# Kept gate and gate loaded ahead; first gate sweep directly behind the gather; residual and shared second product in the sixth group

## The chip, the cores and the metric

One core of one Trainium2 chip runs the whole program. The metric is the device time of one execution in microseconds (us), as the median of several.

## What is computed

Two transformer layers over 256 tokens of width 1024, in 4-byte floats. Layer 0 mixes tokens with sliding-window and sparse attention, layer 1 with latent attention. Both end in a mixture of 64 experts of width 256, of which each token takes 6, and one shared expert; this is the part that the change touches:

```python
h = jax.nn.silu(xb @ w_gate[e]) * (xb @ w_up[e])     # routed, per expert e
...
x = _layer_norm(DEEPNORM_ALPHA * x + h, ln_mix_g[layer], ln_mix_b[layer])
f = _moe(x, router_w[layer], router_bias[layer], expert_w_gate[layer], expert_w_up[layer],
         expert_w_down[layer], shared_w_gate[layer], shared_w_up[layer], shared_w_down[layer])
x = _layer_norm(DEEPNORM_ALPHA * x + f, ln_ffn_g[layer], ln_ffn_b[layer])
```

`f` is the sum of the routed experts' outputs by their gates and the shared expert's output. DEEPNORM_ALPHA is the square root of 2.

## The kernel before

Each engine's program is written out by hand with semaphores between them. The tokens are two chunks of 128 (`tc`); `x_rows` (`xn`, seen as `xrow`) holds them by rows, and `xhi` and `xlo` hold the same values in two fp32r parts, laid out by column chunk (`p t c q`, the column being `q * 8 + c`).

The experts are taken in 8 groups of 8 (`groups`), a group in four pairs j, so 32 pairs in all, numbered p here. Per group, `pe_gather` picks the tokens of the group's experts with one-hot products of `xhi` and `xlo` (c = 0 to 7 through three banks of PSUM), ScalarE and VectorE copy the results into `xg` (`x_gathered`), and `pe_slots` fetches the gates and token numbers, which `gates_in` copies on VectorE. Per pair, `pe_gate_up` makes the product with both experts' gate matrices (m = 0, the gate sweep), then with both up matrices (m = 1, the up sweep); `pe_turn` transposes the gated result; `pe_down` makes the product with the down matrices into PSUM. ScalarE's `y_high` and VectorE's `y_low` split that into two fp32r parts in `lnp`, and `pe_combine` adds them to the sums `ACC` during the next pair.

The weights stream through a ring of four slots, so two pairs. A slot holds gate, up and down of one expert, 1024 KB each. SP's queue issues each load: `refill` waits until PE has finished a pair's gate sweep, up sweep and down product, and behind each of these it issues the same part of the experts two pairs on. Slots 0 to 3 are loaded ahead of the mixture. One expert more, 23 (`KEPT`), is loaded ahead into `keep`, a part of the space of the output projection's weights; the refill that would bring it is left out, and pair 11 reads `keep`. Ahead of the first refill, SP's queue waits for the shared expert's first product (`sgu_pe`), issues the load of the shared down matrix into `xt`, and reads the number of groups from VectorE (`groups_dve`).

Around the groups in `pe_experts` the order is: gather 0, slots 0, the transposes of the shared expert's product (`pe_shared_turns`), then the gate sweep of pair 0. In pair 2 of group 0 PE adds the residual (`pe_residual`: ALPHA times the identity by `xrow`, 4-byte floats), in pair 2 of group 2 the shared expert's second product (`pe_shared_down`). The layer norm behind the mixture (`normed`) reads ACC. `lnp` holds the mix norm's gain and bias until that norm is done.

Of the kernel before, what the change touches and what calls it, by code (L numbers as in the profile page):

```python
# [8 lines left out]
F32R = mybir.dt.float32r  # L9
# [6 lines left out]
P = 128  # L16
# [44 lines left out]
SHARED_DOWN = 2  # L61
KEPT_ROUND = SHARED_DOWN * 2 + 1
KEPT = KEPT_ROUND * 4 + 3

# [11 lines left out]
def constants():  # L76
# [36 lines left out]
    ln_mix_in=32, ln_ffn_in=32, wout_in=16, shared_in=32, shdown_in=16, keep_gu_in=32, keep_dn_in=16, router_in=32, moec_in=16, qk_pe=6, qk_act=6, score_pe=12,  # L113
    max_dve=24, exp_act=12, ptr_pe=12, ptr_act=12, pv_pe=12, o_dve=4, norm_dve=12, out_pe=4, lnmix_dve=2, lnffn_dve=2,
    logit_pe=1, sig_act=1, gate_dve=1, sel_dve=1, sgu_pe=2, ssilu_act=2, sh_dve=2, sht_pe=1, sht_act=2,
    rank_pe=1, rank_dve=1, blank_pool=1, table_dve=1, groups_dve=1, acc_pe=3, alpha_dve=1, tail_pe=1, tailhi_act=2, taillo_dve=2, xt_pe=8, xt_act=6, xt_dve=2)
# [16 lines left out]
def bass_hybrid_block(nc, x, w_in0, sinks, pe_k, ck1, ck2, pe_v, cv1, cv2, w_out0, w_in1, q_norm,  # L133
# [3 lines left out]
    with ctx:  # L137
# [34 lines left out]
        keep = wbig[:, 0:SLOT]  # L172
        wout = v(wbig, c=KC, d=D)
# [90 lines left out]
        alpha_ident = tmp[:, 512:512 + P]  # L264
# [95 lines left out]
        def expert_gate(sp, L, k, e):  # L360
            sp.dma_start(slot[k][:, 0:KC * DE], one(e_gate, L, e).rearrange("(p c) f -> p (c f)", c=KC))\
              .then_inc(sem[f"ga{k // 2}_in{L}"], 16)
# [21 lines left out]
        def refills(sp, L):  # L384

            n_rounds = pass_groups(sp) * (GP // NPAIR)

            def refill(i, kept=None):
                for j in range(NPAIR):
                    mine = [k for k in (2 * j, 2 * j + 1) if k != kept]  # L390
                    sp.wait_ge(sem[f"gu_pe{L}"], (i * NPAIR + j) * 4 + 2)
                    for k in mine:
# [41 lines left out]
        def _(sp):  # L434
# [32 lines left out]
            for k in range(3):  # L467
                load_expert(sp, 0, k, k)
            mixture_loads(sp, 0)
# [17 lines left out]
            load_expert(sp, 1, 2, 2)  # L487
# [278 lines left out]
        def pe_residual(pe, tc):  # L766

            for half in range(2):
                pe.matmul(ACC[tc][:, half * 512:(half + 1) * 512], alpha_ident,
                          xrow[:, tc, half * 512:(half + 1) * 512], start=False, stop=False)  # L770

        def groups(eng, L, group):


            group(0, False, False)
            eng.wait_ge(sem["groups_dve"], L + 1)
            n_groups = pass_groups(eng)
            with eng.Fori(1, SHARED_DOWN) as i:
                group(i, False, False)
            group(SHARED_DOWN, False, False)  # L780
            with eng.Fori(SHARED_DOWN + 1, n_groups - 1) as i:
                group(i, False, True)
            group(n_groups - 1, True, True)
            return n_groups

        def shared_step(i, j, step):

            return isinstance(i, int) and i == step and j == 2
# [39 lines left out]
        def kept(i, j):  # L828

            return isinstance(i, int) and i == SHARED_DOWN and j == GP - 1  # L830

# [4 lines left out]
        def pe_gate_up(pe, L, i, j, beyond):  # L836
# [6 lines left out]
            there = (turn + 1) * 32 - 16 * missing(i, j, beyond)  # L843
            pe.wait_ge(sem[f"ga{j % NPAIR}_in{L}"], there)
# [9 lines left out]
            for m in range(2):  # L854
                if m:
                    pe.wait_ge(sem[f"up{j % NPAIR}_in{L}"], there)
                    pe.wait_ge(sem[f"gates_dve{L}"], i + 1)
                for c in range(KC):
                    if first:
                        pe.wait_ge(sem[f"{'xg_dve' if c % 2 else 'xg_act'}{L}"], c // 2 + 1)  # L860
                    for e in range(2):
                        mm = pe.matmul(BANK[2 + m][CAP * e:CAP * e + CAP, 0:DE], xg[:, c, 2 * j + e, :],  # L862
                                       expert(stored[e])[0][:, c, m, :], start=c == 0, stop=c == KC - 1)
# [419 lines left out]
        def act_moe(act, L):  # L1283
# [257 lines left out]
        def _(dve):  # L1541
# [57 lines left out]
            def normed(tc, part):  # L1599
# [6 lines left out]
                mark(V.tensor_scalar(var[:, 0:1], mv[:, 1:2], LN_EPS, None, ALU.add), "var_dve")  # L1606
# [139 lines left out]
            def routing(L):  # L1746
# [39 lines left out]
                for tc in range(TC):  # L1786
                    ins = V.tensor_scalar(gate[:, tc, :], gate[:, tc, :], gsum[:, tc:tc + 1], ROUTED_SCALE, ALU.mult, ALU.mult)
# [3 lines left out]
            def moe(L):  # L1791

                def shared_gated(tc):

                    dve.wait_ge(sem["ssilu_act"], TC * L + tc + 1)
                    mark(V.tensor_tensor(ssg[tc], ssg[tc], SHARED_BANK[tc][:, DE:2 * DE], ALU.mult), "sh_dve")
# [77 lines left out]
                V.tensor_scalar(alpha_ident, ident, ALPHA, None, ALU.mult).then_inc(sem["alpha_dve"], 1)  # L1874
# [245 lines left out]
```

## Time and profile before

| | us |
|---|---|
| median of 3 executions | 1253.11 (1250.57 to 1255.08) |
| the profiled execution, its own time | 1252.95 |
| its span, first to last instruction | 1251.0 |
| PE busy | 1185.6 (95%) |
| VectorE, ScalarE busy | 363.4 (29%), 257.6 (21%) |
| bytes moved, mean rate | 444.55 MB, 355 GB/s |

The profile comes from one execution. PE is TensorE, DVE is VectorE, ACT is ScalarE, SPq is the queue that SP issues transfers from. L862 is line 862 of the kernel: the gate and up sweeps; L885 is the down product, L763 the shared second product, L769 the residual, L810 the gather, L823 the slots, L754 the shared transposes. A product of 4-byte floats stands in the trace as two instructions, so "x16" are eight of them. The chain of waits is the work that ended last, followed back from the last instruction.

### The profile page before, as it was taken

The page shows a single profiled execution, that of the slowest core. Times are in us where ns is not written, and L with a number is a line of the kernel's source. Part 1 is how long each engine was busy: PE and PEld are TensorE (multiplying, and loading weights), DVE is VectorE, ACT ScalarE, POOL GpSimd, SP SyncE. Part 2 cuts the span into 40 slices and gives each one's busy share as a digit, 9 for nine tenths or more (in the row PEclk, how much of TensorE's full clock was granted, in tenths as well). Part 3 has the DMA queues.
Part 4 walks back from the last instruction along what each step waited for, and adds up shares of the span by engine and source line. Part 5 has one row for each costly group of instructions (what it writes and reads, how often), then busy time and mean ns, then how long its engine had stood idle before and what let it go on. Part 6 is the DMA issues. An engine that isn't in the chain of part 4 may idle for free.

```text
span 1251.0 us, 20352 instructions
## 1 busy us (share of the span) xinstructions
PE 1185.6 (95%) x8235; PEld 675.6 (54%) x8235; DVE 363.4 (29%) x746; ACT 257.6 (21%) x548; POOL 12.1 (1%) x22
## 2 busy tenths in 40 slices
PE   8999899999999998989889999999999999999995
PEld 4555455655556564646445656555546556554542
DVE  0576651212112121212133457121212122121213
ACT  1333321111112111111114532111112111111110
POOL 0000000000000000000000000000000000000000
PEclk9999999999999999999989999999999999999998
DMA  9645459999999999999991537899999999999995
GB/s 348 158 153 218 186 200 419 419 418 419 416 399 419 422 420 420 422 420 419 421 409 62 202 123 290 343 419 419 418 420 400 419 421 420 420 421 420 420 419 232
DMA packets 68810, 444.55 MB, mean 355 GB/s; under 512 B 7696, under 2 KB 12176, under 8 KB 18448
## 3 DMA queue, kind: packets, MB, share of 16 engines
q1 hardware_dynamic: 68752, 443.71, 87.1%
q8 instruction: 45, 0.74, 0.2%
q14 instruction: 13, 0.11, 0.0%
HBM read 442.63 MB, written 1.05 MB: 355 GB/s over the span
## 4 chain that ended last, share of the span: by engine, by line
PE 70%; DMA 25%; DVE 3%; issue 1%; ACT 1%; SPq 0%; POOL 0%; DVEq 0%
PE psum L862 26%; DMA ring<-in_expert_w_up 25%; PE psum L885 11%; PE psum L997 4%; PE psum L696 3%; PE psum L927 3%; PE psum L810 3%; PE psum L588 2%; PE psum L1140 2%; PE psum L732 2%; PE psum L710 1%; PE psum L898 1%; PE psum L641 1%; PE psum L763 1%; PE psum L631 1%; PE psum L651 1%
## 5 line engine op out<-in xcount | busy, mean ns | idle before, releaser
L862 PE MATMUL psum<-ring,arena 128*64 128x256 f32 x4032 | 457.8, 380 | 29.8 <-DMA ring<-in_expert_w_up 17.7
L862 PEld LDWEIGHTS psum<-ring,arena 128*64 128x64 f32 x4032 | 298.0, 137 | 206.3 <-issue 28.1
L885 PE MATMUL psum<-ring,room 128*64 128x512 f32 x1008 | 233.8, 598 | 0.9 <-ACT room L1329 0.9
L1849 DVE TENSOR_TENSOR y_low<-psum,y_high 128x1024 fp32r<-128x1024 f32 x62 | 75.9, 1225 | 361.3 <-ACT y_high L1307 361.3
L885 PEld LDWEIGHTS psum<-ring,room 128*64 128x64 f32 x1008 | 69.3, 136 | 132.6 <-issue 111.4
L1840 DVE SCALAR_TENSOR_TENSOR room<-room,arena,psum 128x256 f32<-128x256 f32 x64 | 30.7, 480 | 342.0 <-PE psum L862 342.0
L1307 ACT CAST y_high<-psum 128x1024 fp32r<-128x1024 f32 x62 | 62.8, 1013 | 242.0 <-PE psum L885 242.0
L1329 ACT COPY room<-psum 128x256 f32<-128x256 f32 x64 | 23.9, 373 | 268.5 <-PE psum L898 268.5
L810 PE MATMUL psum<-onehot,x_high 128*128 128x256 f32 x256 | 66.0, 298 | 0.0
L810 PE MATMUL psum<-onehot,x_low 128*128 128x256 f32 x256 | 62.9, 283 | 0.0
L927 PE MATMUL psum<-y_high,spread 32*128 32x512 f32 x496 | 62.8, 496 | 0.0
L1322 ACT ACTIVATE room<-psum 128x256 f32<-128x256 f32 x64 | 24.6, 384 | 172.1 <-PE psum L862 172.1
L997 PE MATMUL psum<-ring,room 128*128 128x512 f32 x128 | 56.9, 596 | 0.0
L1300 ACT COPY arena<-psum 128x512 f32<-128x512 f32 x64 | 37.6, 587 | 77.7 <-PE psum L810 77.5
L810 PEld LDWEIGHTS psum<-onehot,x_high 128*128 128x128 f32 x256 | 48.2, 188 | 6.4 <-issue 5.9
L927 PE MATMUL psum<-y_low,spread 32*128 32x512 f32 x496 | 49.8, 390 | 0.0
L1830 DVE COPY arena<-psum 128x512 f32<-128x512 f32 x64 | 44.3, 692 | 19.0 <-PE psum L810 18.7
L810 PEld LDWEIGHTS psum<-onehot,x_low 128*128 128x128 f32 x256 | 48.5, 189 | 0.5 <-issue 0.5
L927 PEld LDWEIGHTS psum<-y_high,spread 32*128 32x128 f32 x496 | 23.7, 181 | 30.6 <-issue 30.4
L997 PEld LDWEIGHTS psum<-ring,room 128*128 128x128 f32 x128 | 23.8, 192 | 27.3 <-issue 26.8
L898 PE MATMUL psum<-cst,room 128*128 128x128 f32 x128 | 28.0, 300 | 3.1 <-DVE room L1840 1.9
L696 PE MATMUL psum<-room,ring 128*128 128x512 f32 x64 | 29.2, 598 | 1.4 <-DVE ring L1672 0.9
(245 smaller groups left out, 883.9 us busy)
## 6 DMA issues: line engine op xcount, KB each, us to landing
ring<-in_expert_w_gate SPq DMA_DIRECT2D x126, 1024.0 KB, 15.8
ring<-in_expert_w_up SPq DMA_DIRECT2D x126, 1024.0 KB, 17.5
ring<-in_expert_w_down SPq DMA_DIRECT2D x126, 1024.0 KB, 15.1
ring<-in_swa_nsa_w_in SPq DMA_DIRECT2D x2, 2096.0 KB, 17.7
ring<-in_swa_nsa_w_in SPq DMA_DIRECT2D x8, 512.0 KB, 8.2
room<-in_swa_nsa_w_out SPq DMA_DIRECT2D x2, 2048.0 KB, 7.8
room<-in_mla_w_out SPq DMA_DIRECT2D x1, 4096.0 KB, 25.0
ring<-in_mla_w_in SPq DMA_DIRECT2D x1, 2688.0 KB, 18.5
```

The costliest lines, as they stand in the source:

```text
L696: mm = pe.matmul(OUT[L][tc][:, half * 512:(half + 1) * 512], attot[L][:, c + KC - n, tc * P:(tc + 1) * P], wout[:, c, half * 512:(half + 1 ...
L810: mm = pe.matmul(got[:, :, tc, :], part[:, tc, c, :], onehot[:, tc, :, tc, :], start=part is xhi, stop=part is xlo)
L862: mm = pe.matmul(BANK[2 + m][CAP * e:CAP * e + CAP, 0:DE], xg[:, c, 2 * j + e, :], expert(stored[e])[0][:, c, m, :], start=c == 0, stop=c ...
L885: mm = pe.matmul(PS[0][CAP * e:CAP * e + CAP, half * 512:(half + 1) * 512], ht[:, c, CAP * e:CAP * e + CAP], expert(stored[e])[1][:, c, ha ...
L898: mm = pe.transpose(BANK[2][:, DE + c * P:DE + (c + 1) * P], hh[:, c, :], ident)
L927: mm = pe.matmul(ACC[tc][:, half * 512:(half + 1) * 512], spread[rows, j, tc * P:(tc + 1) * P], part[rows, half * 512:(half + 1) * 512], s ...
L997: return pe.matmul(part_bank(n, tc), xcol[:, c, tc * P:(tc + 1) * P], win0[:, c, n * 512:(n + 1) * 512], start=c == 0, stop=c == KC - 1)
L1300: nc.scalar.copy(xg[:, c, :, :], v(BANK[c % 3], e=GE, s=CAP)).then_inc(sem[f"xg_act{L}"], 1)
L1307: nc.scalar.copy(yhi, PS[0][:, :]).then_inc(sem[f"ya_act{L}"], 1)
L1830: V.tensor_copy(xg[:, c, :, :], v(BANK[c % 3], e=GE, s=CAP)).then_inc(sem[f"xg_dve{L}"], 1)
L1840: V.scalar_tensor_tensor(hh, byc(sg), gslot[:, j, 0:1], byc(BANK[3][:, 0:DE]), ALU.mult, ALU.mult).then_inc(sem[f"h_dve{L}"], 1)
L1849: V.tensor_tensor(ylo, PS[0][:, :], yhi.bitcast(F32), ALU.subtract).then_inc(sem[f"yd_dve{L}"], 1)
```

## The change

An additional gate matrix is kept, expert 22's, in `x_rows` once nothing reads the rows there any more. Slot 2 gets expert 6's gate from the start (`load_ahead`), and expert 2's own gate goes to `lnp` when the mix norm is done; the first refill then leaves gate 6 out. `y_high` of pair 0, which overwrites `lnp`, waits for pair 1's gate sweep. The gate sweep of pair 0 comes directly behind the gather, and slots and shared transposes between it and the up sweep. The shared second product and the residual go to group 5, one part in each of its pairs; the residual is taken from `xhi` and `xlo` with an fp32r identity, at a step of 128 elements within each part. Since the identity no longer carries ALPHA, the gates and the shared product are divided by ALPHA and the epsilon of the norm by its square. Groups 2 and 5 are written out, groups 3 and 4 and group 6 are loops.

```diff
@@ constants @@
-SHARED_DOWN = 2
-KEPT_ROUND = SHARED_DOWN * 2 + 1
+KEPT_GROUP, LATE_GROUP = 2, 5
+KEPT_ROUND = KEPT_GROUP * 2 + 1
 KEPT = KEPT_ROUND * 4 + 3
+AHEAD = 2
@@ tiles @@
+        ahead_gate = v(lnp[:, :], c=KC, f=DE)
-        alpha_ident = tmp[:, 512:512 + P]
+        ident_r = nc.alloc_sbuf_tensor_at("ident_rounded", [P, P], F32R, offset=at_tmp + 4 * 512)[:, :]
+        keep_gate = v(xn[:, :], c=KC, f=DE)
@@ loads @@
+        def load_ahead(sp, L, k):
+            expert_gate(sp, L, k, NSLOT + k)
+            expert_up(sp, L, k, k)
+            expert_down(sp, L, k, k)
+
...
-            refill(0)
+            refill(0, (), (AHEAD,))
             with sp.Fori(1, KEPT_ROUND - 1) as i:
                 refill(i)
-            refill(KEPT_ROUND - 1, NSLOT - 1)
+            refill(KEPT_ROUND - 1, (NSLOT - 1,), (NSLOT - 2,))
...
             load_down(sp, keep, e_down[L, KEPT], sem["keep_dn_in"])
+            sp.wait_ge(sem["lnmix_dve"], TC * (L + 1))
+            expert_gate(sp, L, AHEAD, AHEAD, lnp[:, :])
+            sp.wait_ge(sem[f"xlo_dve{L}"], 3)
+            sp.wait_ge(sem["xt_pe"], 4 * (2 + 2 * L))
+            sp.dma_start(xn[:, :], e_gate[L, KEPT - 1].rearrange("(p c) f -> p (c f)", c=KC)).then_inc(sem["keep_gu_in"], 16)
             sp.wait_ge(sem["sgu_pe"], TC * (L + 1))
             sp.dma_start(shared_down, s_down[L].rearrange("(p c) n -> p (c n)", c=DE // P)).then_inc(sem["shdown_in"], 16)
             sp.wait_ge(sem["groups_dve"], L + 1)
@@ TensorE @@
-        def pe_residual(pe, tc):
+        def pe_residual(pe, L, tc):
+            pe.wait_ge(sem["ident_dve"], L + 1)
             for half in range(2):
-                pe.matmul(ACC[tc][:, half * 512:(half + 1) * 512], alpha_ident,
-                          xrow[:, tc, half * 512:(half + 1) * 512], start=False, stop=False)
+                for part in (xhi, xlo):
+                    pe.matmul(ACC[tc][:, half * 512:(half + 1) * 512], ident_r,
+                              part[:, tc, :, half * 64:(half + 1) * 64].rearrange("p c q -> p q c"), start=False, stop=False)
...
             for m in range(2):
                 if m:
-                    pe.wait_ge(sem[f"up{j % NPAIR}_in{L}"], there)
+                    if first:
+                        pe_slots(pe, L, 0)
+                        pe_shared_turns(pe, L)
+                    pe.wait_ge(sem[f"up{j % NPAIR}_in{L}"], (turn + 1) * 32 - short)
                     pe.wait_ge(sem[f"gates_dve{L}"], i + 1)
...
             pe_gather(pe, L, 0)
-            pe_slots(pe, L, 0)
-            pe_shared_turns(pe, L)
...
-                    if shared_step(i, j, 0):
-                        pe.wait_ge(sem["alpha_dve"], L + 1)
-                        for tc in range(TC):
-                            pe_residual(pe, tc)
-                    if shared_step(i, j, SHARED_DOWN):
-                        for tc in range(TC):
-                            pe_shared_down(pe, L, tc)
+                    if isinstance(i, int) and i == LATE_GROUP:
+                        if j < TC:
+                            pe_shared_down(pe, L, j)
+                        else:
+                            pe_residual(pe, L, j - TC)
@@ ScalarE, y_high @@
                 if not isinstance(p, int) or p:
                     act.wait_ge(sem[f"comb_pe{L}"], p)
+                else:
+                    act.wait_ge(sem[f"gu_pe{L}"], 6)
@@ VectorE @@
-                mark(V.tensor_scalar(var[:, 0:1], mv[:, 1:2], LN_EPS, None, ALU.add), "var_dve")
+                eps = LN_EPS if part == "mix" else LN_EPS / ALPHA ** 2
+                mark(V.tensor_scalar(var[:, 0:1], mv[:, 1:2], eps, None, ALU.add), "var_dve")
...
-                    mark(V.tensor_tensor(ssg[tc], ssg[tc], SHARED_BANK[tc][:, DE:2 * DE], ALU.mult), "sh_dve")
+                    mark(V.scalar_tensor_tensor(ssg[tc], ssg[tc], 1.0 / ALPHA, SHARED_BANK[tc][:, DE:2 * DE], ALU.mult, ALU.mult), "sh_dve")
...
-                V.tensor_scalar(alpha_ident, ident, ALPHA, None, ALU.mult).then_inc(sem["alpha_dve"], 1)
+                V.tensor_copy(ident_r, ident).then_inc(sem["ident_dve"], 1)
```

In both layers the load of slot 2 is now `load_ahead`.

## Rows read from the trace of the kernel before

**Rows 1.** The page's slices, GB/s moved in each of 40.
```profile
GB/s 348 158 153 218 186 200 419 419 418 419 416 399 419 422 420 420 422 420 419 421 409 62 202 123 290 343 419 419 418 420 400 419 421 420 420 421 420 420 419 232
```

**Rows 2.** Windows over layer 0's mixture; columns as in rows 4.
```profile
182.00:350.00 168.00, 165.81 (x1260) 92.49 (x1258) 34.14 (x65) 26.88 (x46) 0.00 (x0) 1.00 1.01 417
...
354.00:620.00 266.00, 252.41 (x2003) 143.70 (x2000) 53.07 (x97) 42.88 (x73) 0.00 (x0) 1.00 1.01 420
```

**Rows 3.** The chain of waits in layer 0's mixture: start us, us, what.
```profile
208.53 3.63 PE psum L769 x8
...
320.85 7.06 PE psum L763 x16
...
350.33 6.91 PE psum L862 x64
...
404.13 6.91 PE psum L862 x64
...
448.15 25.70 DMA ring<-in_expert_w_up
```

**Rows 4.** Short windows: length, busy by engine, PEclk, DMA share, GB/s.
```profile
164.00:168.00 4.00, 4.00 (x17) 2.21 (x15) 3.36 (x23) 0.27 (x1) 0.00 (x0) 1.00 0.00 0
...
180.00:184.00 4.00, 3.98 (x38) 2.37 (x34) 0.00 (x0) 0.38 (x1) 0.00 (x0) 1.00 0.61 195
...
350.00:354.00 4.00, 4.00 (x38) 2.59 (x36) 1.23 (x1) 1.16 (x2) 0.00 (x0) 1.00 0.76 268
...
480.00:490.00 10.00, 7.67 (x57) 3.69 (x55) 1.23 (x1) 1.40 (x2) 0.00 (x0) 1.00 1.01 420
...
768.00:772.00 4.00, 4.00 (x11) 1.85 (x10) 3.63 (x37) 0.39 (x1) 0.00 (x0) 1.00 0.43 174
```

**Rows 5.** Timeline of SP's queue, layer 0: start us, us, what.
```profile
171.63 0.33 SPq L424 DMA_DIRECT2D room<-in_shared_w_down  x1
...
180.60 0.81 SPq L361 DMA_DIRECT2D ring<-in_expert_w_gate  x2
...
189.31 0.80 SPq L355 DMA_DIRECT2D ring<-in_expert_w_down  x2
...
192.77 0.82 SPq L361 DMA_DIRECT2D ring<-in_expert_w_gate  x2
...
201.69 0.80 SPq L355 DMA_DIRECT2D ring<-in_expert_w_down  x2
...
234.64 0.81 SPq L355 DMA_DIRECT2D ring<-in_expert_w_down  x2
...
350.40 0.81 SPq L355 DMA_DIRECT2D ring<-in_expert_w_down  x2
```

**Rows 6.** Timeline ahead of the first gate sweep, PE and DVE.
```profile
175.37 0.95 PE L823 MATMUL psum<-table,onehot 128*128 128x6 f32 x8
...
176.69 0.16 DVE L1823 TENSOR_REDUCE arena<-psum 64x4 f32<-64x8 f32 x1
...
176.86 7.13 PE L862 MATMUL psum<-ring,arena 128*64 128x256 f32 x64
```

**Rows 7.** Durations: combine tail (timeline), then groups (xcount, busy us, mean ns).
```profile
1238.26 0.39 PE L909 MATMUL psum<-y_high,spread 128*128 128x512 f32 x1
...
1238.49 0.40 PE L909 MATMUL psum<-y_low,spread 128*128 128x512 f32 x1
...
L1840 DVE SCALAR_TENSOR_TENSOR room<-room,arena,psum 128x256 f32<-128x256 f32 x64 | 30.7, 480 | 342.0 <-PE psum L862 342.0
...
L1743 DVE TENSOR_TENSOR x_low<-x_rows,x_high 128x512 fp32r<-128x512 f32 x4 | 4.3, 1072 | 0.0
...
L1855 DVE TENSOR_TENSOR y_low<-psum,y_high 128x512 fp32r<-128x512 f32 x4 | 2.8, 692 | 9.0 <-ACT y_high L1313 7.0 <-ACT y_high L1315 2.0
...
L1307 ACT CAST y_high<-psum 128x1024 fp32r<-128x1024 f32 x62 | 62.8, 1013 | 242.0 <-PE psum L885 242.0
...
L1849 DVE TENSOR_TENSOR y_low<-psum,y_high 128x1024 fp32r<-128x1024 f32 x62 | 75.9, 1225 | 361.3 <-ACT y_high L1307 361.3
```

More of the change, by code:

```diff
@@ L112 @@
 BOTH = dict(
-    ln_mix_in=32, ln_ffn_in=32, wout_in=16, shared_in=32, shdown_in=16, keep_gu_in=32, keep_dn_in=16, router_in=32, moec_in=16, qk_pe=6, qk_act=6, score_pe=12,
+    ln_mix_in=32, ln_ffn_in=32, wout_in=16, shared_in=32, shdown_in=16, keep_gu_in=48, keep_dn_in=16, router_in=32, moec_in=16, qk_pe=6, qk_act=6, score_pe=12,
     max_dve=24, exp_act=12, ptr_pe=12, ptr_act=12, pv_pe=12, o_dve=4, norm_dve=12, out_pe=4, lnmix_dve=2, lnffn_dve=2,
     logit_pe=1, sig_act=1, gate_dve=1, sel_dve=1, sgu_pe=2, ssilu_act=2, sh_dve=2, sht_pe=1, sht_act=2,
-    rank_pe=1, rank_dve=1, blank_pool=1, table_dve=1, groups_dve=1, acc_pe=3, alpha_dve=1, tail_pe=1, tailhi_act=2, taillo_dve=2, xt_pe=8, xt_act=6, xt_dve=2)
+    rank_pe=1, rank_dve=1, blank_pool=1, table_dve=1, groups_dve=1, acc_pe=3, ident_dve=1, tail_pe=1, tailhi_act=2, taillo_dve=2, xt_pe=8, xt_act=6, xt_dve=2)
 EACH = ["pick_dve", "slots_pe", "gates_dve", "gather_pe", "xhi_act", "xlo_dve", "xg_act", "xg_dve",
@@ L358, in one, with expert_gate @@
             return w[L, bass.ds(e, 1)].rearrange("a k n -> (a k) n")
-        def expert_gate(sp, L, k, e):
-            sp.dma_start(slot[k][:, 0:KC * DE], one(e_gate, L, e).rearrange("(p c) f -> p (c f)", c=KC))\
+        def expert_gate(sp, L, k, e, dst=None):
+            sp.dma_start(slot[k][:, 0:KC * DE] if dst is None else dst, one(e_gate, L, e).rearrange("(p c) f -> p (c f)", c=KC))\
               .then_inc(sem[f"ga{k // 2}_in{L}"], 16)
@@ L386, in refills, with refill @@
             n_rounds = pass_groups(sp) * (GP // NPAIR)
-            def refill(i, kept=None):
+            def refill(i, kept=(), kept_gate=()):
                 for j in range(NPAIR):
-                    mine = [k for k in (2 * j, 2 * j + 1) if k != kept]
+                    mine = [k for k in (2 * j, 2 * j + 1) if k not in kept]
                     sp.wait_ge(sem[f"gu_pe{L}"], (i * NPAIR + j) * 4 + 2)
-                    for k in mine:
+                    for k in (k for k in mine if k not in kept_gate):
                         expert_gate(sp, L, k, ((i + 1) * NSLOT + k) % NE)
@@ L466, in _ @@
             sp.wait_ge(sem["gates_pe"], 1)
-            for k in range(3):
+            for k in range(2):
                 load_expert(sp, 0, k, k)
+            load_ahead(sp, 0, AHEAD)
             mixture_loads(sp, 0)
@@ L486, in _ @@
             sp.wait_ge(sem["fill_pe"], 16)
-            load_expert(sp, 1, 2, 2)
+            load_ahead(sp, 1, AHEAD)
             sp.wait_ge(sem["fill_pe"], 26)
@@ L777, in groups @@
             n_groups = pass_groups(eng)
-            with eng.Fori(1, SHARED_DOWN) as i:
+            with eng.Fori(1, KEPT_GROUP) as i:
                 group(i, False, False)
-            group(SHARED_DOWN, False, False)
-            with eng.Fori(SHARED_DOWN + 1, n_groups - 1) as i:
+            group(KEPT_GROUP, False, False)
+            with eng.Fori(KEPT_GROUP + 1, LATE_GROUP) as i:
+                group(i, False, True)
+            group(LATE_GROUP, False, True)
+            with eng.Fori(LATE_GROUP + 1, n_groups - 1) as i:
                 group(i, False, True)
@@ L784, in groups @@
             return n_groups
-        def shared_step(i, j, step):
-            return isinstance(i, int) and i == step and j == 2
         def pe_gather(pe, L, i, p=None):
@@ L828, in kept @@
         def kept(i, j):
-            return isinstance(i, int) and i == SHARED_DOWN and j == GP - 1
+            return isinstance(i, int) and i == KEPT_GROUP and j == GP - 1
         def missing(i, j, beyond):
@@ L842, in pe_gate_up @@
                 pe.wait_ge(sem["keep_gu_in"], BOTH["keep_gu_in"] * (L + 1))
-            there = (turn + 1) * 32 - 16 * missing(i, j, beyond)
-            pe.wait_ge(sem[f"ga{j % NPAIR}_in{L}"], there)
+            short = 16 * missing(i, j, beyond)
+            second = isinstance(p, int) and p == 1
+            pe.wait_ge(sem[f"ga{j % NPAIR}_in{L}"], 48 if second else (turn + 1) * 32 - 2 * short)
             first = isinstance(p, int) and p == 0
@@ L861, in pe_gate_up @@
                     for e in range(2):
-                        mm = pe.matmul(BANK[2 + m][CAP * e:CAP * e + CAP, 0:DE], xg[:, c, 2 * j + e, :],
-                                       expert(stored[e])[0][:, c, m, :], start=c == 0, stop=c == KC - 1)
+                        w = expert(stored[e])[0][:, c, m, :]
+                        if (m, e) == (0, 0) and kept(i, j):
+                            w = keep_gate[:, c, :]
+                        if (m, e) == (0, 0) and second:
+                            w = ahead_gate[:, c, :]
+                        mm = pe.matmul(BANK[2 + m][CAP * e:CAP * e + CAP, 0:DE], xg[:, c, 2 * j + e, :], w, start=c == 0, stop=c == KC - 1)
                         if c == KC - 1:
@@ L1786, in routing @@
                 for tc in range(TC):
-                    ins = V.tensor_scalar(gate[:, tc, :], gate[:, tc, :], gsum[:, tc:tc + 1], ROUTED_SCALE, ALU.mult, ALU.mult)
+                    ins = V.tensor_scalar(gate[:, tc, :], gate[:, tc, :], gsum[:, tc:tc + 1], ROUTED_SCALE / ALPHA, ALU.mult, ALU.mult)
                 mark(ins, "gate_dve")
```

## The prediction, made before the changed kernel was run

> **What bounds the kernel now.** I read the page's slices first. Two stretches, slices 7 to 21 and 27 to 39 of 40, move about 420 GB/s all but without a break, and between them the rate falls as low as 62 [rows 1]. These are the two mixtures of experts. A long window gives the rate: 417 GB/s early, 420 later [rows 2]. One expert matrix is 1.0486 MB, so it takes 2.51 us early and 2.50 us late, and a pair of experts (six matrices) takes 15.0 us.
>
> The chain of waits seems to say otherwise: up to 448 us it runs on PE in this layer [rows 3]. It takes PE because four pairs cost it 404.13 - 350.33 = 53.80 us, against 24 x 2.50 = 59.9 us for their weights. PE lives on what the ring and the kept expert hold, until this lead is spent at 448 us; from there the chain jumps over 25.70 us of DMA at a time. So the question is since when the transfer queue has been busy without a gap. The short windows [rows 4] answer it. In layer 0 the queue is empty at 164 to 168 us, starts late in 180 to 184 us (195 x 4 / 420 = 1.86 us of work, so from 182.14, which is 1.54 us after the first refill was issued at 180.60 [rows 5]), and then runs dry once more: 350 to 354 us carries 268 GB/s, a gap of 4 x (1 - 268/420) = 1.45 us. That gap is just behind the issue of pair 11's down matrices at 350.40, which waited for PE. Skipping expert 23 had brought the queue up to PE. Layer 1 repeats it: the 399 of slice 12 stands again as 400 in slice 31 [rows 1]. I call the pairs p0 to p31; a refill issued behind p loads p + 2.
>
> After the gap, nothing but bytes counts: the end of the mixture is the start of p11's down matrices, 350.40 + 1.54 = 351.94 us, plus 110 matrices. The change is worth what it moves that one point.
>
> **First limit, PE.** p11's down matrices are released by PE. Ahead of that lie the residual at 208.53 (3.63 us) and the shared second product at 320.85 (7.06 us) [rows 3]. Both leave, so PE arrives 10.69 us earlier.
>
> **Second limit, the queue.** Two of its matrices go: gate 6 (kept out of the first refill, as it was put into slot 2 from the start, with expert 2's own gate in `lnp`) and gate 22 (in `x_rows`). 2 x 2.51 = 5.0 us.
>
> Their loads are not free by themselves; what hides them is the empty queue. Gate 2 waits for the mix norm and then goes behind the backlog that ends by 164 us in layer 0 and inside 768 to 772 in layer 1 [rows 4]: 2.5 us more still end by 166 and 773. Gate 22 waits for the third x_low, a little before 171.6, and goes ahead of the shared down matrix issued at 171.63 [rows 5]. The two take 5 us from about 173, to 178, and the first refill needs the queue at 180.7. Uncovered, each would cost 2.5 us a layer. The waits now ahead of the shared down load and the refills in SP's queue are all met before PE's first gate sweep ends. No other queue is passed.
>
> **The gate sweep ahead of slots and turns.** The slots begin at 175.37, the turns follow, and the sweeps begin at 176.86 [rows 6]. So the sweep, and with it the first refill, can come 1.49 us earlier; it begins with columns whose copies are made and takes the last one 3 us later. What was hidden is now exposed: `gates_in` on DVE begins when the slots are done and the up sweep waits for it. It ends at 176.85, 1.48 us after the slots began, while slots and turns take PE 1.49 us: 0 to 0.1 us. The shared product with 1/ALPHA takes a form whose like of the same size costs 480 ns [rows 7]; for the two, ahead of the first copy that DVE owes the gather, I estimate 0.1 us over what stood there. I take 0.2 us late for PE in all.
>
> Not all of 1.49 us is kept, since p0's down and p1's down matrices still wait for a PE that is no earlier. Followed through: first refill issued at 179.25, in service at 180.8; four matrices to 190.85; p0's down is released at 189.31 + 0.2 + 1.54 = 191.05 (0.2 us idle); five matrices later (two down, one gate, two up) it is 203.6, and p1's down is released at 201.69 + 0.2 + 1.54 = 203.4. Before, this point was 182.14 + 10 x 2.514 = 207.3. That is 3.7 us: 2.5 for gate 6, 1.2 for the start. At p3's down (twelve more) the queue is at 233.8, PE's release at 234.64 - 3.63 + 0.2 + 1.54 = 232.75: no gap, by 1.0 us. At p11's down, 44 matrices on (gate 22 left out), the queue is at 344.4, PE at 350.40 - 10.69 + 0.2 + 1.54 = 341.45: no gap, by 3 us. The queue is now the later of the two, and the point moves from 351.94 to 344.4: **7.5 us a layer**, made of 5.0 (bytes), 1.2 (start) and the closed gap, less what PE is late.
>
> **The sixth group.** It costs 7.06 us for the shared product [rows 3] and the residual R. R is eight fp32r matmuls of 512 columns in place of eight instructions at 4 bytes. From below: the combine tail's, at 1238.26 and 1238.49 [rows 7], start 0.23 us apart, R = 1.8 us. But they read contiguously, and these read x_high and x_low at a step of 512 B. From above, the strided read that the trace has: x_low takes 1072 ns for 512 elements, where the contiguous y_low takes 692 [rows 7]; at 1.07 us each, R = 8.6 us. I take 2.8, the contiguous row times that ratio of 1.55. The Trainium skill's "SBUF — State Buffer" (Door 1, the note on cachelines) says that an access which crosses to a new 16-byte line pays a penalty, and each column here does; no run shows it for PE yet. By it R lies above 1.8; at 1.8 or at 2.8 the sum is the same, as R is covered either way.
>
> What hides it: from p20 the queue needs 3 x 59.9 us for twelve pairs and PE 3 x 53.8 less one gather (5 us), so 23 us of slack less 7.06 leaves 16 for R; PE already idles 2.3 us of ten in 480 to 490 [rows 4]. Nor does the delay starve the queue: the up matrices of p21 land 25.70 us after issue, so some 17 us of transfers stand ahead of a release, against a lateness of at most 2 + 8.6 (p20 and p21 add 3.5 each and have 2.6 to spare each). Without the cover the cost would be 10 to 16 us a layer. The clock is granted in full in that window (1.00 with PE 77% busy), so a longer idle PE should cost nothing there.
>
> `y_high` of p0 overwrites `lnp` and now waits for p1's gate sweep (192.77 [rows 5]); with 1.01 and 1.22 us for the two casts [rows 7] y_low is done at 195.1, and the combine that needs it follows p1's up sweep, half of 7.13 us [rows 6] on, at 196.3. Behind `y_high` on ScalarE stands only p1's silu. Hidden by 1.2 us. The DVE copy of the identity and the other epsilon: nothing, they replace the like.
>
> **Sum.** 1252.95 (the profiled execution's time; span 1251.0, 2 us around it, and 0.2 under the median of 1253.11) - 2 x 7.5 = 1237.95: **1238.0 us**.
>
> **Rivals.**
> (a) The queue catches PE again, at p0's, p1's or p3's down, where the margins are 0 to 1 us, and 1 to 3 us a layer come back as gaps: 1240 to 1244. For it: DVE's new forms and the y_high wait are on PE's path there. Against: PE loses 3.63 us of work ahead of p3.
> (b) The gain is PE's, as the chain would have it: 10.7 us a layer, 1231.5. Against: it needs more than 420 GB/s.
> (c) The chain read the other way: the two gates land in time that PE sets and are hidden anyway, so only the last part counts and nothing moves, 1252 to 1254. It would need PE's release at p11 not to move.
> (d) The other sign: the strided residual. Its place is p22 and p23; once R exceeds 16 us PE is the last to finish, and beyond 16 + 7.5 = 24 us (3 us a matmul, 13 times the contiguous row, three times the strided one) the kernel is slower. At 4 us a matmul: 1253 + 2 x 8 = 1269.
>
> **How the numbers follow.** Forecast 0.74 (own range 1234.5 to 1240), (a) 0.14, (b) 0.04, (c) 0.05, (d) 0.03. The range 1234 to 1243 takes in the unknown start (0 to 1.5 us a layer), the gap between 0 and its double, and most of (a). A measurement tells 0.3%, 3.8 us, from no change. Faster: forecast, (a), (b), 0.92; same: (c), 0.05; slower 0.03.
>
> **What would show it.** The first refill at 179.3; the shared down load later than 171.6 but landed by 181; no idle queue between 182 and the end of the mixture; p11's down issued near 340 and not followed by a gap; L763 and the residual near 450 us with no gap in the rate; the chain turning to DMA earlier than 448; two gate matrices less per refill stream, the same bytes in all. I am wrong if the rate in the early stretch shows a gap, or if the residual's matmuls take over 1 us.

## The result: 6.2 us of the forecast 15

The change makes the kernel 0.5% faster: 1248.35 us median (1244.57 to 1250.78, 20 runs) against 1254.55 us (1250.57 to 1256.86, 20 runs), a ratio of 0.9952 with a 95% interval of 0.9944 to 0.9960. That is 6.2 us where 15 were forecast, outside the stated range of 1234 to 1243. The profiled execution has a span of 1244.6 us.

The page's slices and its rows for the queues, of the changed kernel (answering to [rows 1]):

```profile
GB/s 349 160 140 233 173 281 398 418 418 419 419 419 419 420 420 419 419 418 419 419 404 46 203 118 342 347 419 419 419 419 418 419 420 420 419 420 418 419 420 205
...
q8 instruction: 59, 0.97, 0.3%
```

The dips of slices 12 and 31 are gone, as forecast. The second row (packets, MB, share of 16 engines' span) is new to the argument: q8 brings instructions, 59 packets of 16 KB here. The page of the kernel before has 45:

```profile
q8 instruction: 45, 0.74, 0.2%
```

The queue of SP in layer 0 (answering to [rows 5]): start us, us, what.

```profile
155.00 0.33 SPq L364 DMA_DIRECT2D lnp<-in_expert_w_gate  x1
...
170.65 0.33 SPq L435 DMA_DIRECT2D x_rows<-in_expert_w_gate  x1
...
171.95 0.33 SPq L437 DMA_DIRECT2D room<-in_shared_w_down  x1
...
179.59 0.81 SPq L364 DMA_DIRECT2D ring<-in_expert_w_gate  x2
...
184.87 0.80 SPq L368 DMA_DIRECT2D ring<-in_expert_w_up  x2
...
190.15 0.80 SPq L358 DMA_DIRECT2D ring<-in_expert_w_down  x2
...
202.53 0.80 SPq L358 DMA_DIRECT2D ring<-in_expert_w_down  x2
...
340.93 0.81 SPq L358 DMA_DIRECT2D ring<-in_expert_w_down  x2
```

Gate 2 goes to `lnp` at 155.00, gate 22 to `x_rows` at 170.65, the shared down matrix at 171.95. The first refill is issued at 179.59 (forecast 179.3) and pair 11's down matrices at 340.93 (forecast 340). PE did there what was forecast of it, within 1 us. The short windows, columns as in [rows 4]:

```profile
184.00:188.00 4.00, 2.85 (x18) 1.16 (x16) 1.41 (x4) 0.37 (x1) 0.00 (x0) 1.00 1.01 393
...
188.00:192.00 4.00, 4.00 (x30) 2.01 (x28) 0.00 (x0) 0.00 (x0) 0.00 (x0) 1.00 1.03 393
...
196.00:200.00 4.00, 3.89 (x34) 1.67 (x32) 0.75 (x2) 0.37 (x1) 0.00 (x0) 1.00 0.87 363
...
200.00:204.00 4.00, 4.00 (x28) 1.87 (x26) 0.41 (x1) 1.01 (x1) 0.00 (x0) 1.00 0.94 358
...
348.00:352.00 4.00, 4.00 (x30) 1.42 (x24) 1.26 (x4) 0.37 (x1) 0.00 (x0) 1.00 1.00 412
...
480.00:490.00 10.00, 10.00 (x78) 5.34 (x80) 1.22 (x1) 1.77 (x3) 0.00 (x0) 1.00 1.01 417
```

There is no gap behind pair 11 any more, but the opening is no longer full: 393, 393, 363 and 358 GB/s where a full window has 420. These four windows lack 1.6 us of transfers. The chain of waits in layer 0 (answering to [rows 3]; L777 is the shared second product, L785 the residual): start us, us, what.

```profile
414.26 24.70 DMA ring<-in_expert_w_up
...
459.84 3.63 PE psum L777 x8
...
475.67 3.63 PE psum L777 x8
...
491.50 2.17 PE psum L785 x4
...
505.87 2.17 PE psum L785 x4
...
537.68 22.18 DMA ring<-in_expert_w_up
...
564.08 26.06 DMA ring<-in_expert_w_up
...
594.35 25.70 DMA ring<-in_expert_w_up
```

The chain turns to DMA at 414, earlier than 448, as forecast. Then the sixth group holds it on PE from 439 to 538, and DMA has it again to the end. The last jump ends at 620.05; before it ended at 597.76 + 25.76 = 623.52. The last up matrices of layer 0 land 3.5 us earlier, 3.8 counted from the first gather.

**A measure that is finer than the median.** The time ahead of the mixture varies between executions of one kernel: the first gather begins at 170.78 us in one profile of old_order and at 173.47 in another. So for each profile I took the stretch from the first gather product to the root of the first norm behind the mixture (GpSimd's L1529 in the kernel before), the *stage*. In the kernel before:

```profile
171.04 0.68 PE L810 MATMUL psum<-onehot,x_high 128*128 128x256 f32 x1
...
636.05 0.55 POOL L1529 TENSOR_TENSOR small<-small 128x1 f32<-128x1 f32 x1 [475.07 <-DVE small L1606]
```

That is 465.0 us in layer 0 and 464.7 in layer 1. The three kernels profiled twice agree within 0.4 us in the mean of the layers and within 0.5 us in one layer; all others have one profile. The column "code" is the number of q8 packets in the page.

| kernel | ratio to before (95%) | stage, layers 0 and 1, us | mean against before | code |
|---|---|---|---|---|
| before | 1 | 465.0, 464.7 | 0 | 45 |
| changed | 0.9952 (0.9944 to 0.9960) | 461.2, 461.6 | -3.4 | 59 |
| again (the same) | 0.9931 (0.9917 to 0.9946) | 461.7, 461.7 | -3.1 | 59 |
| split_only | 1.0026 (1.0014 to 1.0039) | 466.6, 466.4 | +1.7 | 59 |
| split_pe | 1.0029 (1.0014 to 1.0044) | 467.0, 467.4 | +2.4 | 59 |
| split_rest | 1.0008 (0.9998 to 1.0018) | 465.2, 465.0 | +0.3 | 45 |
| unrolled | 1.0065 (1.0046 to 1.0085) | 469.6, 468.1 | +4.0 | 66 |
| moves_only | 1.0019 (1.0007 to 1.0032) | 466.1, 465.9 | +1.2 | 59 |
| no_ahead | 0.9962 (0.9943 to 0.9980) | 462.3, 463.7 | -1.8 | 59 |
| no_kept_gate | 0.9977 (0.9963 to 0.9991) | 464.1, 464.9 | -0.3 | 59 |
| neither_gate | 1.0011 (0.9997 to 1.0024) | 464.7, 467.3 | +1.1 | 59 |
| old_order | 0.9930 (0.9910 to 0.9950) | 460.8, 460.9 | -4.0 | 59 |
| old_order_again | 0.9946 (0.9932 to 0.9959) | 461.1, 461.1 | -3.7 | 59 |
| hold_start | 0.9944 (0.9930 to 0.9958) | 461.8, 463.3 | -2.3 | 59 |
| late_six | 0.9940 (0.9920 to 0.9959) | 460.9, 461.4 | -3.7 | 52 |
| no_residual | 0.9966 (0.9953 to 0.9979) | 461.0, 462.2 | -3.2 | 59 |
| compact | 0.9911 (0.9897 to 0.9925) | 460.2, 460.1 | -4.7 | 45 |
| compact_again | 0.9911 (0.9896 to 0.9926) | 460.4, 460.1 | -4.6 | 45 |
| compact_new_order | 0.9932 (0.9918 to 0.9946) | 460.9, 460.8 | -4.0 | 45 |
| compact_spread | 0.9941 (0.9928 to 0.9955) | 461.1, 460.8 | -3.9 | 45 |

### The profile page after: what moved, and what is told of

Its sections match the earlier page's. It is cut to its first block, busy times and chain, and to the rows that moved or that the text cites. A ratio compares the mean times of both kernels' runs of the same rounds, so it can differ in the third digit from the quotient of the medians.

```text
span 1244.6 us, 20258 instructions
## 1 busy us (share of the span) xinstructions
PE 1186.4 (95%) x8235; PEld 676.0 (54%) x8235; DVE 363.4 (29%) x746; ACT 257.2 (21%) x548; POOL 12.1 (1%) x22
## 4 chain that ended last, share of the span: by engine, by line
PE 78%; DMA 16%; DVE 3%; issue 1%; ACT 1%; SPq 0%; POOL 0%; DVEq 0%
PE psum L886 29%; DMA ring<-in_expert_w_up 16%; PE psum L908 14%; PE psum L825 5%; PE psum L1016 4%; PE psum L950 4%; PE psum L710 3%; PE psum L602 2%; PE psum L1159 2%; PE psum L746 2%; PE psum L921 2%; PE psum L724 1%; PE psum L655 1%; PE psum L777 1%; PE psum L645 1%; PE psum L665 1%
## 5 line engine op out<-in xcount | busy, mean ns | idle before, releaser
L886 PE MATMUL psum<-ring,arena 128*64 128x256 f32 x3968 | 449.8, 380 | 21.7 <-DMA ring<-in_expert_w_up 14.2
L886 PEld LDWEIGHTS psum<-ring,arena 128*64 128x64 f32 x3968 | 294.1, 137 | 189.5 <-issue 27.9
```

## The experiments

Three theories stood at the start. **F**: the written-out groups 5 and 6 make more code, and fetching it delays the weights. **R**: the queue waits for PE's releases in pairs 0 and 1, so the early start and gate 6 are worth less. **S**: the strided residual delays PE.

### The code by itself

again. 

> The changed kernel once more, as the reference for the other runs on the same chip. It should be 6 us (0.5%) faster than the kernel before, as measured; the forecast had said 15 us.

Measured: 0.9931, 8.5 us faster where the first series had 6.2; its stage agrees with the first profile's within 0.4 us in the mean of the layers. So ratios of one kernel differ by 0.2% between series, and differences as small as that between two kernels are read from the stage.

split_only changes one loop of the kernel before, on each engine:

```diff
-            with eng.Fori(SHARED_DOWN + 1, n_groups - 1) as i:
-                group(i, False, True)
+            with eng.Fori(SHARED_DOWN + 1, 5) as i:
+                group(i, False, True)
+            group(5, False, True)
+            with eng.Fori(6, n_groups - 1) as i:
+                group(i, False, True)
```

> The kernel before, with groups 5 and 6 written apart (3 and 4 a loop, 5 by itself, 6 a loop of one) and nothing else changed: the same instructions run in the same order from more code. Theory F (fetches): the page of the changed kernel shows 59 instruction packets where the kernel before has 45, and each takes one transfer engine for about 1 us; an expert matrix has landed only when its slowest engine is done, so more code costs 1 to 1.7 us a layer, 2 to 3.4 us in all: 1256.5 to 1258. Theory R (restarts at pairs 0 and 1 cost the gain) and theory S (the strided residual) expect no difference, within 0.5 us, and only more instruction packets in the page.

Measured: 0.26% slower (3.3 us), 1.7 us a layer in the stage: F. The chain of split_only in layer 0:

```profile
478.24 25.71 DMA ring<-in_expert_w_up
508.17 26.45 DMA ring<-in_expert_w_up
538.83 26.34 DMA ring<-in_expert_w_up
569.39 25.72 DMA ring<-in_expert_w_up
```

The reader is to see the second and third jump: 26.45 and 26.34 us where the others, and all in the kernel before, take 25.7. Same issue and same bytes, and 0.7 us more until the up matrices have landed. Two such jumps make 1.4 of the 1.7 us. Over 410 to 580 us of layer 0, the kernel before has no row for q8, and its rate is hardly higher (0.25 MB more, 0.6 us at 420 GB/s). First the kernel before, then split_only:

```profile
DMA packets 9818, 71.52 MB, mean 421 GB/s; under 512 B 1088, under 2 KB 1088, under 8 KB 1088
...
q1 hardware_dynamic: 9818, 71.52, 101.4%
```

```profile
DMA packets 9776, 71.27 MB, mean 419 GB/s; under 512 B 1084, under 2 KB 1084, under 8 KB 1084
...
q8 instruction: 8, 0.13, 0.3%
```

split_pe makes the same edit where `eng is nc.tensor`, split_rest where it is not, and unrolled writes out groups 3, 4 and 5:

```diff
+            for k in (3, 4, 5):
+                group(k, False, True)
+            with eng.Fori(6, n_groups - 1) as i:
+                group(i, False, True)
```

> The kernel before with groups 5 and 6 written apart in TensorE's program alone. split_only cost 3.3 us with the same work; if it is TensorE's fetches that the transfer engines carry (16 KB packets of queue q8), all of it is seen here: 3 us slower, 59 packets in q8. If the price lies in the other engines' programs: no difference.

> The counterpart: the same split in the programs of ScalarE and VectorE alone. Theory F: their added code is small, q8 stays at 45 packets, within 0.5 us of the kernel before. The rival, loops and branches of the other engines holding PE up: 3 us slower.

> The kernel before with groups 3, 4, 5 and 6 all written out, one written-out group more than split_only. Theory F in proportion: about 3.5 packets more a layer than split_only, 0.8 us more a layer, so 4.5 to 5 us slower than before in all. If the price is one of loops and their entries and not of fetches, it falls, since a loop less runs.

Measured: the price follows TensorE's code. With it alone 0.29% slower and 59 packets; with the others' alone 0.08%, not told from nothing, and 45; one group more, 66 packets and 0.65%. In the stage, 7 packets more a layer cost 1.7 to 2.4 us and 10.5 cost 4.0. The last is steeper than the 0.8 us on top of split_only that I expected. In layer 0, 1.7 of its 4.5 us come when the weights have landed: the last up sweep takes 5.36 us, where split_only's takes 3.67. Why is open. The row of unrolled's chain:

```profile
630.18 5.36 PE psum L864 x32
```

unrolled has a loop less, so loop entries aren't the price.

moves_only adds to the split the two moves of the change, with the old residual:

```diff
-                    if shared_step(i, j, 0):
...
-                    if shared_step(i, j, SHARED_DOWN):
...
+                    if isinstance(i, int) and i == 5:
+                        if j < TC:
+                            pe_shared_down(pe, L, j)
+                        else:
+                            pe.wait_ge(sem["alpha_dve"], L + 1)
+                            pe_residual(pe, j - TC)
```

> The kernel before, with its own residual and the shared second product moved to group 5, gates and sweep order untouched. The gap at 350 us closes in every theory, worth up to 1.45 us a layer. Theory F takes 1 to 1.7 us a layer back for the code: within 1 us of the kernel before. Theories R and S expect 2 to 3 us faster.

Measured: 0.19% slower, and 0.5 us a layer better than split_only. So with the gates as they were, PE's 10.7 us of freed time are worth 0.5 us in the stage, not the 1.45 of the gap's length. Where the rest went is shown under "Why the prediction was wrong".

### The gates and the order

no_ahead puts expert 2's own gate into slot 2 and drops the rest of the scheme; no_kept_gate drops the load into `x_rows`; neither_gate drops both:

```diff
-            expert_gate(sp, L, k, NSLOT + k)
+            expert_gate(sp, L, k, k)
...
-            refill(0, (), (AHEAD,))
+            refill(0)
...
-            refill(KEPT_ROUND - 1, (NSLOT - 1,), (NSLOT - 2,))
+            refill(KEPT_ROUND - 1, (NSLOT - 1,))
```

> The changed kernel without the gate ahead: slot 2 gets expert 2's own gate, the first refill brings gate 6, y_high of pair 0 doesn't wait. The forecast's step (2.5 us of queue time a layer) says 5.0 us slower than the changed kernel, 1253. Theory R says that at pair 1 the queue was waiting for PE's releases, so that a matrix less there is worth less: 2 to 3 us slower in all, 1250 to 1251, and the windows from 198 to 204 us full.

> The changed kernel without the kept gate of expert 22 (the refill of round 4 brings it). All theories: 5.0 us slower than the changed kernel, since the queue runs without a gap there, about 1253. If it is less, the queue waits for something else there too.

> The changed kernel with neither gate saved: only the sweep order and the two moves are left. The forecast's terms say 10 us slower than the changed kernel less nothing, 1258, which is slower than before; theory R with F says 7 to 8 us slower, 1255 to 1256, the same as before or a little slower.

Measured against again, each by its ratio to the kernel before in its own series: no_ahead 0.31% slower, no_kept_gate 0.46%, neither_gate 0.8% (against the first series of the change 0.10%, 0.25% and 0.59%). In the stage, from the mean of both profiles of the change, the gate ahead is worth 1.5 us a layer and the kept gate 2.9; both together 4.4. The forecast had 2.5 each. The kept gate is worth its bytes and a little more (2.7 in layer 0, 3.2 in layer 1); the gate ahead is worth less than its bytes (0.8 and 2.1). That is R's side of it, and so are no_ahead's windows, nearly full where the changed kernel's carry 363 and 358 (its first gather begins 2.3 us later, at 173.62):

```profile
196.00:200.00 4.00, 3.93 (x40) 2.17 (x35) 0.48 (x2) 0.27 (x1) 0.00 (x0) 1.00 1.00 412
200.00:204.00 4.00, 3.95 (x24) 1.56 (x26) 0.26 (x1) 0.37 (x1) 0.00 (x0) 1.00 1.01 424
```

old_order puts the first slots and transposes back ahead of the first gate sweep:

```diff
-                    if first:
-                        pe_slots(pe, L, 0)
-                        pe_shared_turns(pe, L)
...
             pe_gather(pe, L, 0)
+            pe_slots(pe, L, 0)
+            pe_shared_turns(pe, L)
```

> The changed kernel with slots and shared transposes ahead of the first gate sweep again. The forecast's step (1.2 us a layer from the earlier start) says 2.4 us slower than the changed kernel. Theory R: the first refill starts 1.3 us later, but the up sweep ends 0.3 us earlier and the releases of pairs 0 and 1 set the pace: within 1 us of the changed kernel, with the gap at 198 to 204 us smaller.

> old_order once more, as the reference for hold_start: its stage was 1.9 us a layer shorter than the changed kernel's in the profile, so 2 to 4 us faster than the 1248.35 of the changed kernel: 1244 to 1246.

Measured: 0.9930 and 0.9946, the same as the changed kernel within what the series differ by; the stage is 0.6 us a layer shorter in the mean of two profiles each. (The 1.9 us a layer that two of the expectations name isn't in the table: 460.8 and 460.9 against 461.2 and 461.6.) The new order gains nothing and rather costs. Windows of old_order:

```profile
184.00:188.00 4.00, 3.08 (x16) 1.13 (x18) 1.34 (x4) 0.37 (x1) 0.00 (x0) 1.00 1.00 422
...
196.00:200.00 4.00, 3.88 (x30) 1.48 (x32) 0.74 (x2) 0.37 (x1) 0.00 (x0) 1.00 1.01 422
...
200.00:204.00 4.00, 4.00 (x34) 2.25 (x32) 1.23 (x1) 1.01 (x1) 0.00 (x0) 1.00 1.01 424
```

They are full where the changed kernel's carry 393, 363 and 358. hold_start keeps the new order and holds only SP's queue:

```diff
             sp.wait_ge(sem["groups_dve"], L + 1)
+            sp.wait_ge(sem["sht_pe"], L + 1)
             refills(sp, L)
```

> The changed kernel, with SP's queue held until the shared transposes are done, so that the first refill is issued about 1.5 us later though PE's order stays the new one. If the early start itself does harm (the queue runs dry between the releases of pairs 0 and 1 and each restart is slow), this is 2 to 3 us faster than the changed kernel and its windows from 184 to 204 us are full. If the later up sweep (0.8 us) is what costs, or nothing does, it stays within 1 us of the changed kernel.

Measured: 0.9944, the same as the changed kernel, but its stage is 0.9 us a layer longer, 0.3 in layer 0 and 1.6 in layer 1. Counted from the first gather, its first refill is issued 2.4 us (layer 0) and 2.2 us (layer 1) later than the changed kernel's, not 1.5. In layer 0 the windows did become full:

```profile
188.00:192.00 4.00, 2.85 (x15) 1.12 (x16) 1.41 (x4) 0.37 (x1) 0.00 (x0) 1.00 0.99 412
...
192.00:196.00 4.00, 4.00 (x34) 2.25 (x32) 0.00 (x0) 0.00 (x0) 0.00 (x0) 1.00 1.02 422
...
196.00:200.00 4.00, 4.00 (x40) 2.49 (x36) 1.23 (x1) 1.30 (x2) 0.00 (x0) 1.00 1.01 420
...
200.00:204.00 4.00, 3.88 (x30) 1.58 (x30) 0.74 (x2) 0.37 (x1) 0.00 (x0) 1.00 1.00 418
```

and nothing was gained. In layer 1 the second window behind the start carries only 350 GB/s:

```profile
792.00:796.00 4.00, 3.95 (x22) 1.52 (x24) 0.03 (x1) 0.00 (x0) 0.00 (x0) 1.00 0.90 350
```

So the half of R that a restart of the queue does harm falls: full windows gave nothing back. Its other half is borne out in layer 0, where a start 2.4 us later costs 0.3 us, since the stream is waiting for the same releases by pair 1. In layer 1 the later start costs 1.6 us; why the layers differ is open. PE's later up sweep is the likely cause of the 0.6 us that the new order costs, not a shown one: the changed kernel issues the first up refill 5.28 us behind the gate refill, the kernel before 3.45 us, and counted from the first gather it comes 0.5 us later in both layers.

### The residual and the group it is in

late_six runs groups 3 to 5 in one loop and does the late work in group 6; no_residual omits the call of `pe_residual`, so it leaves the residual out of the result.

```diff
-KEPT_GROUP, LATE_GROUP = 2, 5
+KEPT_GROUP, LATE_GROUP = 2, 6
...
-            with eng.Fori(LATE_GROUP + 1, n_groups - 1) as i:
-                group(i, False, True)
```

> The changed kernel with the residual and the shared product in group 6 in place of 5, and groups 3 to 5 in one loop, so that one written-out group less is fetched (passes beyond the eighth group are left out, which these inputs don't take). Theory F: some 3 instruction packets a layer fewer, 0.4 to 0.9 us a layer faster than the changed kernel. Theory R: the same within 0.5 us. Theory S: the delay has less time to be made good, so the same or slower.

> The changed kernel with the residual left out of the computation altogether. In its trace the eight residual products take 4.3 us a layer (0.54 us each, 2.4 times the contiguous ones) in group 5. If the queue hides them, as forecast: the same as the changed kernel within 0.5 us. Theory S, the sixth group delays the end or the releases: 2 us or more faster.

Measured: late_six 0.9940 against 0.9931, inconclusive in time; its stage is 0.5 us shorter than the change's, with 52 packets, which agrees with F and is close to what two profiles differ by. no_residual isn't faster (0.9966 against 0.9931 and 0.9952, and in the stage the same within 0.1 us), though 4.3 us of PE work a layer are gone: S falls.

### A version without the code

compact keeps both gates and the old order, and finds the late work places in groups that are written out anyway:

```diff
-            with eng.Fori(KEPT_GROUP + 1, LATE_GROUP) as i:
-                group(i, False, True)
-            group(LATE_GROUP, False, True)
-            with eng.Fori(LATE_GROUP + 1, n_groups - 1) as i:
+            with eng.Fori(KEPT_GROUP + 1, n_groups - 1) as i:
                 group(i, False, True)
...
+                    if last and j < TC:
+                        pe_shared_down(pe, L, j)
...
                     pe_down(pe, L, i, j, last, beyond)
+                    if kept(i, j):
+                        for tc in range(TC):
+                            pe_residual(pe, L, tc)
```

> The changed kernel with no group written out beyond those of before: the residual goes behind pair 11's down product (group 2 is written out anyway), the shared second product into pairs 0 and 1 of the last group, slots and transposes stand ahead of the first gate sweep as before. Theory F: the 3.3 us of code come back, 1242 to 1243.5. Against it: 7 us of PE work in the last group may end late by 0 to 2 us a layer; then 1244 to 1247. If code costs nothing here: 1246 or more.

> compact once more, as the reference for compact_spread on this chip: 1242 to 1243.5.

Measured: 1242.30 and 1243.65 us, 0.9911 both times, the fastest kernel of the study; its stage is 1.4 us a layer shorter than the changed one's. But it beats old_order's by 0.8 us, not by 1.7. The chain at the end of layer 0 in compact:

```profile
531.73 25.72 DMA ring<-in_expert_w_up
...
578.35 3.63 PE psum L777 x8
...
594.18 3.63 PE psum L777 x8
...
623.97 3.65 PE psum L902 x16
```

No jump over DMA after 557: PE is the last to finish, held up by the 7.3 us of L777 in the last group. The weights themselves land 1.9 us a layer earlier than old_order's (table below), which is the code's price; 1.1 of it came back as time at the end. compact_new_order has the first gate sweep directly behind the gather; compact_spread moves one half of the shared product behind the residual:

```diff
-                    if last and j < TC:
-                        pe_shared_down(pe, L, j)
+                    if last and j == 0:
+                        pe_shared_down(pe, L, 1)
...
                             pe_residual(pe, L, tc)
+                        pe_shared_down(pe, L, 0)
```

> The same with the first gate sweep directly behind the gather, as in the change. Theory R: the start brings nothing, within 0.8 us of compact, if anything slower, as old_order's stage was 1.9 us shorter than the changed kernel's. The forecast's step says 2.4 us faster than compact.

> compact, with one half of the shared second product behind the residual in group 2 and only the other half in the last group. If compact lost at the end because PE was late there by 7 us of added work, the last jump over DMA comes back and this is 1 to 2 us faster than compact. If 7.8 us behind pair 11's down product open a gap in the transfers instead, it is the same or slower, with a window below 400 GB/s near 345 us.

Measured: the new order costs 0.6 us a layer in the stage here too (0.9932 against 0.9911). compact_spread is slower than compact, 0.9941, by its other branch:

```profile
348.00:352.00 4.00, 4.00 (x19) 1.75 (x19) 0.00 (x0) 0.00 (x0) 0.00 (x0) 1.00 1.00 414
...
352.00:356.00 4.00, 4.00 (x40) 2.70 (x38) 0.00 (x0) 0.38 (x1) 0.00 (x0) 1.00 0.53 193
```

7.8 us of PE work behind pair 11's down product are more than the backlog holds, and a gap of 2.2 us opens, the very gap that the change had closed.

## Why the prediction was wrong

**What bounds the kernel** was right for the kernel before and the changed one: their mixtures end on a jump over DMA. "After the gap, nothing but bytes counts" was not: the same bytes took 1.7 us a layer more in split_only.

**First limit, PE**: right. PE came to pair 11's down product at 340.93 against 350.40, 9.5 us earlier, or 9.8 counted from the first gather, where the sum has 10.7 less 0.2. Of the missing 0.7 us, 0.3 are the up sweep (0.5 late for 0.2); 0.4 stay open.

**Second limit, the bytes** (5.0 us a layer): 4.4 by removal of each. Right for the kept gate (2.9), too high for the gate ahead (1.5), which is saved while the queue lives from release to release.

**The gate sweep ahead of slots and turns** (1.2 us a layer): failed. PE was late by 0.5 us (13.5 us from the first gather to the first up refill, 13.0 before), not by 0.2, and the step as a whole costs 0.6 us by old_order. What is late next was in the text (p0's and p1's down); the margins of 0 to 0.3 us there were taken for none lost, and the opening lacks 1.6 us of transfers. This was rival (a), given 0.14; by itself it would have given 1240 to 1244, not 1248.

**The closed gap** (the rest of the 7.5, some 1.4 us): failed by two thirds, as moves_only shows 0.5. The step that failed is the end of the mixture as the start of p11's down matrices plus 110 matrices at the mean rate: whole matrices don't land with the mean. Each matrix's load counts up its semaphore in sixteen parts, PE waits for the last of them, and the trace has the time of each. For the last pair's two up matrices, in us from the first gather, layers 0 and 1:

| kernel | code | mean of the 32 parts | last part | lag |
|---|---|---|---|---|
| before | 45 | 450.2, 449.8 | 452.5, 452.1 | 2.3, 2.3 |
| split_only | 59 | 451.0, 450.9 | 454.1, 453.9 | 3.0, 3.0 |
| moves_only | 59 | 449.3, 449.4 | 453.6, 453.3 | 4.2, 3.9 |
| changed | 59 | 444.8, 444.9 | 448.7, 449.0 | 3.9, 4.1 |
| old_order | 59 | 444.5, 444.4 | 448.3, 448.4 | 3.8, 3.9 |
| compact | 45 | 443.7, 443.6 | 446.4, 446.4 | 2.7, 2.8 |
| compact_spread | 45 | 446.2, 446.0 | 448.6, 448.3 | 2.3, 2.4 |

Closing the gap (split_only to moves_only) brings the mean 1.7 and 1.4 us forward, as much as was forecast, but the last part trails it by 1.2 and 0.9 us more. compact_spread, which has a gap behind pair 11 again, has the shorter lag again. Around that gap the lag of a pair's two gates falls from 3.3 us in both layers (pair 12) to 1.5 and 1.9 (pair 14), in compact from 3.5 and 3.3 only to 3.2 and 3.3. So a gap isn't all loss: the late parts catch up in it.

**The sixth group, costed at nothing**: failed, with as much weight as the order of the start (1.7 us against the 0 of the sum; there 0.6 lost for 1.2 gained). What I costed there was right: the residual took 4.3 us (chain rows 491.50 and 505.87, 2.17 us for four; 0.54 us each, between the bounds of 0.23 and 1.07 and above the value taken, 0.35), the shared product 7.3, the queue hid both, 417 GB/s in the window from 480 to 490 with PE 100% busy, and the clock stayed at 1.00. By the Trainium skill's "SBUF — State Buffer" (Door 1, the note on cachelines), each access that crosses to a new line pays a penalty; the trace now agrees for TensorE: the strided products of 512 columns start 0.49 us apart, 2.1 times the contiguous 0.23. What I left out was that the group had to be written out for this. That costs 1.7 us a layer with no work moved at all.

Added up a layer, from kernel to kernel: split_only +1.7 (code), moves_only -0.5, neither_gate 0.0 (the new order and the new residual), the change -4.4 (gates) make the -3.3 that it measured in the stage; the medians of the first series say -3.1. Each step is the difference of two kernels, so the sum has to close. What it tells is that a term has no size of its own: the order costs 0.6 with the gates saved, and in the mean nothing without them (from moves_only to neither_gate layer 0 is 1.4 us shorter and layer 1 1.4 us longer, each by one profile).

**How the code costs.** Shown: the price follows TensorE's code and the q8 packets, and it sits in the landing of the weights. The mean rate doesn't tell it. Windows of the kernel before and of the changed kernel over the same stretch:

```profile
181.00:618.00 437.00, 421.80 (x3290) 238.50 (x3286) 87.22 (x162) 70.30 (x120) 0.00 (x0) 1.00 1.01 417
```

```profile
181.00:618.00 437.00, 425.44 (x3324) 240.82 (x3324) 88.73 (x165) 71.76 (x123) 0.00 (x0) 1.00 1.01 417
```

Equal bytes, to what the row resolves, with 2 matrices (5.0 us) less to bring; and yet the last up matrices land only 3.8 and 3.1 us earlier from the first gather. The table above has the difference: the mean of their parts lands 5.4 and 4.9 us earlier, and the lag of the last part has grown by 1.6 and 1.9. Likewise split_only's mean is 0.8 and 1.0 us later and its lag 0.8 and 0.7 longer, the 1.7 us together. So the sixteen parts drift apart, and more so with more code. From the page, q8's 59 packets take 0.3% of 16 engines' span, 0.003 x 16 x 1244.6 / 59 = 1 us of one engine each. That it is these packets that set single engines back fits all kernels of the table but isn't shown: no row names the engine of a packet or of a part.

## What to carry to other kernels

Writing a loop's iteration out is not free under a saturated weight stream: price the added code of the engine with the most instructions as transfers, before what it hides. A transfer started earlier is worth only what the releases right behind it leave; with a margin near zero, count it as nothing. And a window's mean rate is no measure of when a whole matrix lands: take the landing of its last part for that, which is where a jump of the chain ends.

## What the runs showed beside

TensorE's program has a price in the transfer queue: about 0.24 to 0.38 us a layer for each 16 KB packet more (1.7 us for 7; 4.0 for 10.5, of which 1.7 in one layer came behind the weights) while the weights stream at 420 GB/s; split_rest shows none for the other engines' added code. fp32r moving operands of 512 columns at a step of 512 B start 0.49 us apart, contiguous ones 0.23. And the time from the start to the first gather differs by up to 4.5 us between executions of nearly the same code (170.7 to 175.2 us), while the stage repeats to some tenths, so that a difference of 0.1% is read from the stage and not from the medians.
